# Retention's first three sum steps moved into the last slots of the GDN stage, decay powers made earlier

## The chip, the cores and the metric

The kernel runs on the 8 cores of one Trainium2 chip, one program for all of them. Each core works on one of the 4 samples and one half of its sequence, and no core waits for another. The metric is device time in microseconds, that of the slowest core; lower is better.

## The reference

One layer of a hybrid backbone: modulated RMS norm, one input projection shared by a gated DeltaNet (GDN, 4 heads) and retention (4 heads), norms and gates, one output projection, then a SwiGLU block and a last norm. The part that the change touches is retention's state sums: rotary keys, decay powers, and the sum of keys times values over chunks.

```python
rk = apply_rope(rk.reshape(b, tl, N_HEADS_RET, HEAD_DIM), cos, sin) * (HEAD_DIM ** -0.5)
rv = rv.reshape(b, tl, N_HEADS_RET, HEAD_DIM)
lg = jax.nn.log_sigmoid(ret_decay_logit.astype(f32))
...
zeta = jnp.exp(lg * (CHUNK - 1.0 - pos))
g_chunk = jnp.exp(lg * CHUNK)[..., None]
def step(R, xs):
    q_c, k_c, v_c = xs
    o = jnp.einsum('bhik,bhkv->bhiv', q_c * xi[..., None], R)
    R = g_chunk * R + jnp.einsum('bhjk,bhjv->bhkv', k_c * zeta[..., None], v_c)
    return R, o
```

## The kernel before

Engine programs are written by hand, one per engine (`pe_program` for TensorE, `act_program` ScalarE, `dve_program` VectorE, `pool_program` GpSimd, `sp_program` the SyncE queue), in the order in which each engine runs them, with semaphores between them. On the core that is shown the stages are: norms and head 0's projection (to about 200 us), GDN's four heads (to 880 us), retention for two pairs of heads (to about 1190 us), and the feed-forward part.

**GDN's slots.** `gdn_plan` (line 183) writes a list of slots, 78 for each head and 89 for the last (h 3, `rel` 0 to 88). In a slot TensorE does one level of up to four groups of chunks (inverting a triangular matrix level by level: product, ScalarE copy `Xs`, product, VectorE predicated merge into `yT`), and one step of the recurrence: `y` (`bank<-vtok`, `bank<-Sb`), ScalarE's copy `yb`, the state product, VectorE's `Sb`. In the last head a step falls on the slots whose `rel` is 1 or 2 modulo 3, from slot 64 on, and ends with slot 86; its output product follows a slot later (`bank<-yb,qkr`), so slot 87 holds the last. `pe_modulate` puts pieces of another product (`bank<-kT,scv`, `bank<-vtok,scv`) into slots 8 to 71 of the last head. After slot 75 no new group starts, and the slots get emptier.

**The tail of the last head.** `pe_gdn` (line 947) then waits for the last group, does `pe_sumproj` for sum steps 0 and 1 and four `pe_tail`: transposes of `ysc` (VectorE's normalised and gated output), each copied out by ScalarE (`act_tail_y`) before the next. Then `end_of` is a barrier over the five engines. Behind it `sp_program` loads `rpos` (written into `kqT`) and GpSimd loads `rwq`.

**Retention's sums.** A sum step u takes two chunks: u 0 is the context, 1 to 8 the far chunks, 9 to 16 the core's own. `pe_sumproj(p, u)` makes keys (16 products of 256 columns with `rwk`) and values (16 more) in four blocks of 8; VectorE rotates the keys (`dve_sumrope`, four operations into `rts`, with the tables `cs_sb` that GpSimd loads in slot 73); GpSimd puts them together (`kn`) and scales them by the decay powers (`kd`, with `kds` and `kfs`); ScalarE copies the values (`vring`); TensorE multiplies the two (`bank<-vring,kd`). For u of 2 and more the keys wait for the rotation of u-2 and the values for the copy of u-2. Behind the barrier ScalarE first makes the powers: `lgc` in two activations, a VectorE multiplication, then `kds`, `kfs`, `gC`; VectorE waits for `gC` before its first rotation. Later, in `act_sums` (line 1647), ScalarE does `act_decays(u-3)` just ahead of the values' copy of u, for u 3 to 6, and the first of these waits for `rpos`.

Of the kernel before, what the change touches and what calls it, by code (L numbers as in the profile page):

```python
# [205 lines left out]
def build():  # L206
# [26 lines left out]
    with top:  # L233
# [90 lines left out]
        rwq = SB(esE, "rwq", [128, 8, 512], BF16)  # L324
        lgc = SB(esE, "lgc", [128, 8], F32)
        Dsum = SB(esE, "Dsum", [128, 4, 128], F32)
        arow = SB(esE, "arow", [128, 2, 4, 128], F32)
        kds = SB(esE, "kds", [128, 2, 2, 2, 2], F32)
        kfs = SB(esE, "kfs", [128, 2, 16, 2], F32)
        gC = SB(esE, "gC", [128, 12], F32)  # L330
        kown = SB(esE, "kown", [128, NOWN, 2, 128], BF16); vown = SB(esE, "vown", [128, NOWN, 2, 128], BF16)
        S0b = SB(esE, "S0b", [128, NOWN, 2, 128], BF16)
        rts = [SB(esE, "rts%d" % i, [128, 4, 2, 2, 64], F32) for i in range(2)]
# [3 lines left out]
        kd = [SB(esE, "kd%d" % i, [128, 2, 2, 128], BF16) for i in range(3)]  # L337
        kd1 = SB(esE, "kdr", [128, 2, 2, 128], BF16)
# [13 lines left out]
        rst = [SB(esE, "rst%d" % i, [128, 4, 4], F32) for i in range(2)]  # L352
        esE.close()
# [126 lines left out]
        NS = len(sums)  # L480
        outs = list(range(OWN1 - 2, OWN0 - 1, -2))
# [354 lines left out]
        def pe_tail(pe, h, g):  # L836
# [250 lines left out]

        def pe_sumproj(pe, p, u):
            kind, c0 = sums[u]
            if u >= 2:  # L1090
                pe.wait_ge(*r_rot.at(p, u - 2))
            else:
                pe.wait_ge(*d_rwk.at(p))
                if p:
                    pe.wait_ge(*r_qrot.at(p - 1, NO - 2 + u))
            for j in range(2):
                for k in range(8):
                    m = pe.matmul(banks[u % 2][:, j * 256:(j + 1) * 256], hT[:, k, (c0 + j) * 128:(c0 + j + 1) * 128], rwk[:, k, 0:256], k == 0, k == 7)
            m.then_inc(*r_k.up((p, u)))
            if u >= 2:  # L1100
                pe.wait_ge(*r_vt.at(p, u - 2))
            elif p:
                pe.wait_ge(*r_zs.at(p - 1, NO - 2 + u))
            for j in range(2):
                for k in range(8):
                    m = pe.matmul(banks[2 + u % 2][:, j * 256:(j + 1) * 256], hT[:, k, (c0 + j) * 128:(c0 + j + 1) * 128], rwk[:, k, 256:512], k == 0, k == 7)
            m.then_inc(*r_v.up((p, u)))

        def pe_sums(pe, p):
            for u in range(2, NS + 2):  # L1110
# [217 lines left out]
        def act_program(act):  # L1328
# [5 lines left out]

            act.activation(lgc[:], rowf[:, RO_RL:RO_RL + 8], AF.Exp, scale=-1.0).then_inc(*rc_act.up("e"))
            act.wait_ge(*rc_act.at("e"))
            act.activation(lgc[:], lgc[:], AF.Ln, bias=1.0).then_inc(*rc_act.up("l"))
            act.wait_ge(*rc_dve.at("lg"))
            for hh in range(4):
                for d in range(2):  # L1340
                    lg = lgc[:, d * 4 + hh:d * 4 + hh + 1]
                    act.activation(kds[:, d, hh // 2, :, hh % 2], csmf[:, 2 + d:3 + d].to_broadcast([128, 2]), AF.Exp, scale=lg)
                lg = lgc[:, 4 + hh:5 + hh]
                act.activation(kfs[:, hh // 2, :, hh % 2], csmf[:, 8:24], AF.Exp, scale=lg).then_inc(*rc_act.up(("kd", hh)))
            act.activation(gC[:, 0:8], lgc[:], AF.Exp, scale=float(C))
            act.activation(gC[:, 8:12], lgc[:, 4:8], AF.Exp, scale=float(C * 16)).then_inc(*rc_act.up("gC"))
# [290 lines left out]

        def act_decays(act, hh):
# [8 lines left out]
        def act_sums(act, p):  # L1647
            for u in range(NS + 2):
                if p == 0 and 3 <= u < 7:
                    act_decays(act, u - 3)  # L1650
                if u < NS:
                    kind, c0 = sums[u]
                    if kind == "own":
                        if p and c0 == OWN0:
                            act.wait_ge(*r_o.at(p - 1, NO - 1))
                        dst = vown[:, c0 - OWN0:c0 - OWN0 + 2, :, :]
                    else:
                        if p and u < 3:
                            act.wait_ge(*r_sum.at(p - 1, NO - 1))
                            act.wait_ge(*r_yp.at(p - 1, NO - 1))  # L1660
                        dst = vn[u % 3]
                    act.wait_ge(*r_v.at(p, u))
# [1052 lines left out]
```

## Time and profile before

| | us |
|---|---|
| time, median of 3 runs | 1720.45 (1720.04 to 1720.99) |
| the profiled execution's own time | 1732.41 |
| span of its slowest core (core 6) | 1730.9 |
| spans of the other cores | 1705.3 to 1724.6 |
| TensorE busy, core 6 | 1562.8 (90% of the span) |
| VectorE, ScalarE, GpSimd busy | 1005.1, 784.6, 614.0 |

The span runs from a core's first to its last instruction. The profiled execution is one execution; its time is 12 us over the median of the timed runs, and its cores 6 and 7 have a lower mean granted clock (0.948 and 0.950) than the other six (0.964 to 0.972). TensorE's busy time counts pipelined products up to a modelled end.

### The profile page before, as it was taken

How to read it: one execution, taken by the hardware profiler on the slowest of the kernel's cores; microseconds unless marked ns; L12 is line 12 of the kernel's file. 1: busy time of each engine (PE TensorE's matmuls, PEld its weight loads, DVE VectorE, ACT ScalarE, POOL GpSimd, SP SyncE). 2: the span in 40 equal slices, each digit the busy share in tenths (PEclk: the TensorE clock that was granted, in tenths of full speed). 3: DMA queues.
4: the chain of work that ended last, by engine and by line, in shares of the span. 5: the costliest groups of instructions: out<-in, count | busy, mean ns of one | idle time of the engine just before them, and what ended most of it. 6: DMA issues, size and time to landing. Idle time of an engine off the chain costs nothing. (4 is left out here: it accounts for less than half of the span.)

```text
span 1730.9 us, 35485 instructions; the slowest of 8 cores (1705.3 to 1730.9 us)
## 1 busy us (share of the span) xinstructions
PE 1562.8 (90%) x14019; PEld 992.3 (57%) x14174; DVE 1005.1 (58%) x2568; ACT 784.6 (45%) x2199; POOL 614.0 (35%) x843
## 2 busy tenths in 40 slices
PE   6698899999999998998979989876989999999998
PEld 1465576667666766556658767763434444444443
DVE  0584678987898789756844683795443232232222
ACT  0563456665666566443542471375331352351211
POOL 1131554454445444323335666672210121121110
PEclk9799999999999998999978878998999999999999
DMA  9861001000100000336320211334999787796791
GB/s 269 248 151 13 8 8 14 8 2 8 14 8 2 2 9 26 98 102 152 92 29 1 26 25 42 106 50 98 193 202 177 122 114 129 122 115 104 108 112 49
DMA packets 155685, 136.67 MB, mean 79 GB/s; under 512 B 22272, under 2 KB 138624, under 8 KB 155520
## 3 DMA queue, kind: packets, MB, share of 16 engines
q0 software_dynamic: 117808, 55.68, 27.2%
q1 hardware_dynamic: 37712, 78.70, 13.9%
q8 instruction: 114, 1.87, 0.4%
q14 instruction: 51, 0.42, 0.1%
HBM read 181.65 MB, written 8.39 MB: 110 GB/s over the span
## 5 line engine op out<-in xcount | busy, mean ns | idle before, releaser
L138 DVE CAST_PREDICATED yT<-lm,bank 128x256 bf16<-128x256 uint8 (+1 forms) x728 | 281.1, 408 | 118.4 <-PE bank L107 116.4
L107 PE MATMUL bank<-yT,hT 128*128 128x512 bf16 x1379 | 308.3, 381 | 10.4 <-DMA hT<-w_fi 6.8
L107 PEld LDWEIGHTS bank<-yT,hT 128*128 128x128 bf16 x1408 | 137.6, 98 | 175.0 <-issue 14.5
L147 POOL DMA_DIRECT2D hT<-w_fi x88 | 77.9, 890 | 403.2 <-PE bank L107 403.2
L107 PE MATMUL bank<-hT,wqk 128*128 128x512 bf16 (+2 forms) x670 | 184.7, 366 | 3.0 <-DVE kT L132 0.8
L107 PEld LDWEIGHTS bank<-yT,Xs 128*128 128x128 bf16 x1248 | 106.2, 98 | 101.7 <-ACT Xs L116 58.0
L116 ACT CAST Xs<-bank 128x128 bf16<-128x128 f32 x624 | 143.6, 271 | 43.9 <-PE bank L107 39.3
L107 PE MATMUL bank<-yT,Xs 128*128 128x64 bf16 x1248 | 146.3, 195 | 14.0 <-ACT Xs L116 12.9
L113 ACT ACTIVATE sg<-bank 128x512 bf16<-128x512 f32 x88 | 52.6, 598 | 221.9 <-PE bank L107 221.7
L107 PE MATMUL bank<-rwk,hT 128*128 128x256 bf16 x1088 | 144.9, 300 | 5.6 <-DVE rts L122 5.6
L122 DVE TENSOR_TENSOR hT<-bank,sg 128x512 bf16<-128x512 f32 x64 | 44.2, 691 | 173.8 <-PE bank L107 146.8
L107 PE MATMUL bank<-yT,Mn 128*128 128x64 bf16 x1248 | 126.5, 196 | 12.8 <-DVE yT L138 4.2
L107 PEld LDWEIGHTS bank<-rwk,hT 128*128 128x128 bf16 x1088 | 115.3, 107 | 27.1 <-DVE rts L122 5.7
L116 ACT CAST yT<-bank 128x256 bf16<-128x256 f32 (+2 forms) x188 | 86.4, 460 | 90.0 <-PE bank L107 88.2
L107 PE MATMUL bank<-Xs,yT 128*128 128x64 bf16 x1040 | 123.9, 194 | 0.0
L107 PE MATMUL bank<-wfo,hT 128*128 128x512 bf16 x502 | 115.0, 379 | 0.5
L107 PEld LDWEIGHTS bank<-yT,Mn 128*128 128x128 bf16 x1248 | 82.5, 99 | 50.5 <-DVE yT L138 32.1
L122 DVE TENSOR_TENSOR rts<-bank,cs_sb 128x256 f32<-128x256 f32 x200 | 70.6, 415 | 64.2 <-PE bank L107 61.3
L122 POOL TENSOR_TENSOR Ks<-ktg,neG 128x256 bf16<-128x256 bf16 x104 | 63.7, 612 | 108.1 <-DVE ktg L119 103.4
L107 PE MATMUL bank<-yT,g 128*128 128x512 bf16 (+2 forms) x361 | 94.9, 380 | 3.8 <-DVE zs L132 2.3
L113 ACT ACT_TABLE_LOAD x72 | 92.4, 1283 | 7.5 <-PE bank L107 5.3
L107 PEld LDWEIGHTS bank<-Xs,yT 128*128 128x128 bf16 x1040 | 80.5, 99 | 24.9
(249 smaller groups left out, 3378.1 us busy)
## 6 DMA issues: line engine op xcount, KB each, us to landing
hT<-w_fi POOLq DMA_DIRECT2D x88, 512.0 KB, 8.5
xt<-xs SPq DMA_DIRECT2D x34, 512.0 KB, 9.4
ob<-w_fo SPq DMA_DIRECT2D x22, 512.0 KB, 7.9
hT<-ada_w SPq DMA_DIRECT2D x8, 1024.0 KB, 16.5
kT<-ada_w SPq DMA_DIRECT2D x8, 1024.0 KB, 6.2
vtok<-ada_w SPq DMA_DIRECT2D x8, 1024.0 KB, 6.3
out<-ob SPq DMA_DIRECT2D x16, 512.0 KB, 2.8
wqk<-w_in POOLq DMA_DIRECT2D x16, 256.0 KB, 6.0
```

What stands on the lines that cost most here:

```text
L107: return self.carry(self.real.matmul(out, lhsT, rhs, start=start, stop=stop)) if self.real else Nothing()
L113: return self.carry(self.real.activation(out, in_, func, **kw)) if self.real else Nothing()
L116: return self.carry(self.real.copy(out, in_)) if self.real else Nothing()
L122: return self.carry(self.real.tensor_tensor(out, a, b, op)) if self.real else Nothing()
L138: return self.carry(self.real.copy_predicated(out, mask, data)) if self.real else Nothing()
L147: return self.real.dma_start(out=out, in_=in_)
```

## The change

- TensorE does the twelve blocks of sum steps 0, 1 and 2 one at a time at the end of twelve slots of the last head: keys behind slots 72, 73, 79, 80, 84 and 85 (table `UK`), values behind 74, 75, 81, 82, 86 and 87 (`UV`). Behind the slots it does step 3, two tails, step 4 and two tails.
- VectorE's rotations of steps 0, 1, 2 stand behind slots 77, 82 and 87 (`UR`), that of step 3 between the tails. ScalarE's copies of the values stand behind slots 77, 83, 88 (`UT`). GpSimd's part stands behind slots 79 and 84 and behind the last (`UP`).
- ScalarE makes `lgc` in slot 11, VectorE negates it in slot 16, the powers follow in slots 50, 53, 56 and 59 (`HH`) of the last head.
- Behind the barrier `pe_sums` starts its projections with u 5, VectorE with 4, ScalarE and GpSimd with 3.
- Three of the moved steps write to other banks (`kbank`, `vbank`), with waits of their own, and buffers in SBUF change places so that the early ones lie where the GDN stage no longer reads.

```diff
+        UK = {72: (0, 0), 73: (0, 1), 79: (1, 0), 80: (1, 1), 84: (2, 0), 85: (2, 1)}
+        UV = {74: (0, 0), 75: (0, 1), 81: (1, 0), 82: (1, 1), 86: (2, 0), 87: (2, 1)}
+        UR = {77: 0, 82: 1, 87: 2}
+        UT = {77: 0, 83: 1, 88: 2}
+        UP = {79: 0, 84: 1}
+        HH = {50: 0, 53: 1, 56: 2, 59: 3}
...
         def pe_gdn(pe):
             for sl in plan:
                 (pe_slot0, pe_slot1, pe_slot2)[sl["rel"] % 3](pe, sl)
-            pe.wait_ge(*wt_ok.at(4 * NG - 1))
-            for u in range(2):
-                pe_sumproj(pe, 0, u)
-            for g in range(4):
-                pe_tail(pe, 3, g)
+                if sl["h"] == 3 and sl["rel"] in UK:
+                    pe_sumkeys(pe, 0, *UK[sl["rel"]])
+                if sl["h"] == 3 and sl["rel"] in UV:
+                    pe_sumvalues(pe, 0, *UV[sl["rel"]])
+            pe_sumproj(pe, 0, 3)
+            pe_tail(pe, 3, 0)
+            pe_tail(pe, 3, 1)
+            pe_sumproj(pe, 0, 4)
+            pe_tail(pe, 3, 2)
+            pe_tail(pe, 3, 3)
...
+        def kbank(p, u):
+            return banks[6] if (p, u) == (0, 0) else banks[u % 2]
+        def vbank(p, u):
+            return banks[(7, 0)[u]] if p == 0 and u < 2 else banks[2 + u % 2]
...
+        def pe_sumkeys(pe, p, u, j):
+            kind, c0 = sums[u]
+            if j == 0:
+                if p == 0 and u == 0:
+                    pe.wait_ge(*d_rwk.at(p))
+                    pe.wait_ge(*z_ok.at(3, 3))
+                elif p == 0 and u == 1:
+                    pe.wait_ge(*wt_ok.at(4 * NG - 3))
+                elif p == 0 and u == 2:
+                    pe.wait_ge(*r_vt.at(0, 1))
+                elif u >= 2:
+                    pe.wait_ge(*r_rot.at(p, u - 2))
...
+            for k in range(8):
+                m = pe.matmul(kbank(p, u)[:, j * 256:(j + 1) * 256], hT[:, k, (c0 + j) * 128:(c0 + j + 1) * 128], rwk[:, k, 0:256], k == 0, k == 7)
+            if j == 1:
+                m.then_inc(*r_k.up((p, u)))
...
         def act_gdn(act):
...
                     act_modulate(act, sl["rel"])
+                    if sl["rel"] == 11:
+                        act_rates(act)
+                    if sl["rel"] in HH:
+                        act_powers(act, HH[sl["rel"]])
+                    if sl["rel"] in UT:
+                        act_sumvalues(act, 0, UT[sl["rel"]])
...
         def dve_gdn(dve):
...
+                    if sl["rel"] in UR:
+                        dve_sumrope(dve, 0, UR[sl["rel"]])
...
+            dve_tail_y(dve, 3, 1)
+            dve_sumrope(dve, 0, 3)
+            dve_tail_y(dve, 3, 2)
...
         def pool_gdn(pool):
...
+                if sl["h"] == 3 and sl["rel"] in UP:
+                    pool_sum(pool, 0, UP[sl["rel"]])
+            pool_sum(pool, 0, 2)
```

Where the instructions stand, engine by engine; a row is line, operation, output and inputs, shape, and a count where it repeats. First TensorE in slots 84 to 87, before:

```order
L107 MATMUL bank<-yb,qkr 128x128
L107 MATMUL bank<-yT,Ks 128x128 x2
L107 MATMUL bank<-vtok,yT 128x128
L107 MATMUL bank<-Sb,yT 128x128 x2
L107 MATMUL bank<-yb,yT 128x128
L107 MATMUL bank<-vtok,yT 128x128
L107 MATMUL bank<-Sb,yT 128x128 x2
L107 MATMUL bank<-yb,qkr 128x128 x2
```

and of the changed kernel:

```order
L107 MATMUL bank<-yb,qkr 128x128
L107 MATMUL bank<-yT,Ks 128x128 x2
L107 MATMUL bank<-rwk,hT 128x256 x8
L107 MATMUL bank<-vtok,yT 128x128
L107 MATMUL bank<-Sb,yT 128x128 x2
L107 MATMUL bank<-yb,yT 128x128
L107 MATMUL bank<-rwk,hT 128x256 x8
L107 MATMUL bank<-vtok,yT 128x128
L107 MATMUL bank<-Sb,yT 128x128 x2
L107 MATMUL bank<-yb,qkr 128x128
L107 MATMUL bank<-rwk,hT 128x256 x8
L107 MATMUL bank<-yb,qkr 128x128
```

A block of eight products with `rwk` now stands behind each of these slots: in front of the recurrence's `bank<-vtok,yT` in two of them, in front of the output product `bank<-yb,qkr` in one, and behind the last one.

Next TensorE from the end of the slots through the barrier, before:

```order
L107 MATMUL bank<-rwk,hT 128x256 x64
L110 MATMUL bank<-idb,ysc 128x128 x16
L107 MATMUL bank<-rwk,hT 128x256 x32
L107 MATMUL bank<-vring,kd 128x128 x4
L107 MATMUL bank<-vring,kdr 128x128 x4
L107 MATMUL bank<-rwk,hT 128x256 x32
```

and of the changed kernel (the first row holds the block of slot 87 and step 3):

```order
L107 MATMUL bank<-rwk,hT 128x256 x40
L110 MATMUL bank<-idb,ysc 128x128 x8
L107 MATMUL bank<-rwk,hT 128x256 x32
L110 MATMUL bank<-idb,ysc 128x128 x8
L107 MATMUL bank<-vring,kd 128x128 x4
L107 MATMUL bank<-vring,kdr 128x128 x4
L107 MATMUL bank<-vring,kd 128x128 x8
L107 MATMUL bank<-rwk,hT 128x256 x32
```

The first projection behind the barrier was that of step 2 and is now that of step 5; the products of `vring` and `kd` for three steps run ahead of it in one piece.

Last ScalarE from the tail's copies on, before:

```order
L116 COPY yT<-bank 128x512 x4
L113 ACTIVATE lgc<-rowf 128x8
L113 ACTIVATE lgc<-lgc 128x8
L113 ACTIVATE kds<-csmf,lgc 128x2 x2
L113 ACTIVATE kfs<-csmf,lgc 128x16
```

and of the changed kernel:

```order
L113 ACTIVATE junk,oss<-oacc 128x128 x2
L116 CAST vring<-bank 128x512
L113 ACTIVATE oss<-oss 128x16 x2
L116 COPY yT<-bank 128x512 x4
L116 CAST S0b<-S0f 128x256
L113 ACTIVATE of<-cstf,lgc 128x128
L113 ACTIVATE arow<-kqT,lgc 128x128
L113 ACTIVATE of<-cstf,lgc 128x128
L113 ACTIVATE arow<-kqT,lgc 128x128
L116 CAST vring<-bank 128x512
```

The rates and powers (`lgc`, `kds`, `kfs`, `gC`) no longer stand between the last tail and the sums. One `vring` copy stands ahead of the tail's `oss`, and `of`/`arow`, which read what `rpos` brings, are now second in line behind the barrier.

## Rows read from the trace of the kernel before

**Rows 1.** The cores: span and mean granted TensorE clock.

```profile
core 1: 1715.8 us, clock 0.964
...
core 6: 1730.9 us, clock 0.948
```

**Rows 2.** Windows of core 6: length, busy per engine, PEclk, DMA share, GB/s.

```profile
860.00:865.00 5.00, 3.97 (x54) 2.55 (x52) 4.22 (x16) 3.52 (x16) 2.10 (x5) 1.00 1.04 194
...
870.00:875.00 5.00, 3.94 (x34) 2.26 (x33) 2.99 (x11) 2.77 (x14) 0.90 (x2) 0.50 0.00 0
...
908.00:912.00 4.00, 4.00 (x35) 3.34 (x34) 0.95 (x4) 1.76 (x5) 2.44 (x3) 0.81 0.00 0
```

**Rows 3.** Timeline of core 6, end of the GDN stage: start, length, engine, operation.

```profile
879.87 0.29 PE L107 MATMUL bank<-yb,qkr 128*128 128x128 bf16 x1 [0.39 <-DVE oacc L122]
...
879.95 9.76 PE L107 MATMUL bank<-rwk,hT 128*128 128x256 bf16 x64
...
881.48 1.28 ACT L113 ACT_TABLE_LOAD   x1
...
883.83 2.19 DVE L132 SCALAR_TENSOR_TENSOR ysc<-oacc,oss,zs 128x128 bf16<-128x128 f32 x8
...
891.75 0.40 PE L110 MATMUL bank<-idb,ysc 128*128 128x128 bf16 x4 [0.68 <-ACT yT L116]
```

**Rows 4.** Timeline of core 6, around the barrier and the first sum steps.

```profile
893.94 0.34 SPq L147 DMA_DIRECT2D kqT<-cst  x1
...
897.31 2.74 DVE L122 TENSOR_TENSOR rts<-bank,cs_sb 128x256 f32<-128x256 f32 x8 [2.71 <-ACT gC L113]
...
898.79 5.39 PE L107 MATMUL bank<-rwk,hT 128*128 128x256 bf16 x32 [5.57 <-DVE rts L122]
...
904.22 0.59 ACT L116 CAST vring<-bank 128x512 bf16<-128x512 f32 x1 [6.04 <-PE bank L107]
...
906.40 0.40 ACT L113 ACTIVATE of<-cstf,lgc 128x128 f32<-128x128 f32 x1
...
907.29 0.39 ACT L113 ACTIVATE arow<-kqT,lgc 128x128 f32<-128x128 f32 x1
...
917.76 2.54 PE L107 MATMUL bank<-rwk,hT 128*128 128x256 bf16 x18
```

**Rows 5.** Timeline of core 1, TensorE, the same place.

```profile
878.10 0.29 PE L107 MATMUL bank<-yb,qkr 128*128 128x128 bf16 x1 [0.39 <-DVE oacc L122]
...
913.49 3.66 PE L107 MATMUL bank<-rwk,hT 128*128 128x256 bf16 x32
```

**Rows 6.** Timeline of core 6, ScalarE: yb of slots 67, 70, 73, 76.

```profile
843.33 0.27 ACT L116 CAST yb<-bank 128x128 bf16<-128x128 f32 x1 [0.63 <-PE bank L107]
...
850.43 0.27 ACT L116 CAST yb<-bank 128x128 bf16<-128x128 f32 x1 [0.72 <-PE bank L107]
...
856.65 0.27 ACT L116 CAST yb<-bank 128x128 bf16<-128x128 f32 x1 [0.26 <-PE bank L107]
...
862.15 0.27 ACT L116 CAST yb<-bank 128x128 bf16<-128x128 f32 x1 [0.26 <-PE bank L107]
```

**Rows 7.** Timeline of core 6, TensorE: a modulation piece; first products of slots.

```profile
843.88 0.65 PE L107 MATMUL bank<-kT,scv 128*128 128x256 f32 x2
...
868.97 0.29 PE L107 MATMUL bank<-vtok,yT 128*128 128x128 bf16 x1
...
878.88 0.29 PE L107 MATMUL bank<-vtok,yT 128*128 128x128 bf16 x1 [0.44 <-DVE Sb L132]
```

**Rows 8.** Timeline of core 6: VectorE in slot 78, ScalarE in slot 60.

```profile
867.32 0.78 DVE L138 CAST_PREDICATED yT<-lm,bank 128x256 bf16<-128x256 uint8 x2 [0.78 <-PE bank L107]
...
827.86 0.37 ACT L116 CAST yT<-bank 128x256 bf16<-128x256 f32 x1 [1.45 <-PE bank L107]
```

**Rows 9.** Timeline of core 6: GpSimd after the first rotation.

```profile
898.82 1.41 POOL L122 TENSOR_TENSOR kn<-rts 128x256 bf16<-128x256 f32 x2 [2.53 <-DVE rts L122]
```

**Rows 10.** DMA issues: tile, queue, count, KB, median us to landing.

```profile
kqT<-cst SPq DMA_DIRECT2D x1, 128.0 KB, 3.6
```

More of the change, by code:

```diff
@@ L323, in build @@
         cs_sb = SB(esE, "cs_sb", [128, NCH, 128], BF16)
-        rwq = SB(esE, "rwq", [128, 8, 512], BF16)
+        rts = [SB(esE, "rts%d" % i, [128, 4, 2, 2, 64], F32) for i in range(2)]
         lgc = SB(esE, "lgc", [128, 8], F32)
-        Dsum = SB(esE, "Dsum", [128, 4, 128], F32)
-        arow = SB(esE, "arow", [128, 2, 4, 128], F32)
         kds = SB(esE, "kds", [128, 2, 2, 2, 2], F32)
         kfs = SB(esE, "kfs", [128, 2, 16, 2], F32)
[L330 to L333, printed above, removed]
+        gC = SB(esE, "gC", [128, 12], F32); SB(esE, "gap0", [128, 24], F32)
         kn = SB(esE, "kn", [128, 2, 2, 128], BF16)
@@ L336, in build @@
         vn = [vring[:, i, :].rearrange("p (j h x) -> p j h x", j=2, h=2) for i in range(3)]
-        kd = [SB(esE, "kd%d" % i, [128, 2, 2, 128], BF16) for i in range(3)]
-        kd1 = SB(esE, "kdr", [128, 2, 2, 128], BF16)
+        rwq = SB(esE, "rwq", [128, 8, 512], BF16)
+        Dsum = SB(esE, "Dsum", [128, 4, 128], F32)
+        arow = SB(esE, "arow", [128, 2, 4, 128], F32)
+        kown = SB(esE, "kown", [128, NOWN, 2, 128], BF16); vown = SB(esE, "vown", [128, NOWN, 2, 128], BF16)
+        S0b = SB(esE, "S0b", [128, NOWN, 2, 128], BF16)
         S0f = [SB(esE, "S0f%d" % i, [128, 2, 128], F32) for i in range(2)]
@@ L352, in build @@
         rst = [SB(esE, "rst%d" % i, [128, 4, 4], F32) for i in range(2)]
+        SB(esE, "gap1", [128, 384], F32)
+        kd = [SB(esE, "kd%d" % i, [128, 2, 2, 128], BF16) for i in range(3)]
+        kd1 = SB(esE, "kdr", [128, 2, 2, 128], BF16)
         esE.close()
@@ L847, in pe_tail @@
             else:
-                pe.wait_ge(*z_ok.at(3, 3))
+                pe.wait_ge(*r_rot.at(0, 0))
             for j in range(4):
@@ new lines, in pe_sumvalues @@
+        def pe_sumvalues(pe, p, u, j):
+            kind, c0 = sums[u]
+            if j == 0:
+                if p == 0 and u == 0:
+                    pe.wait_ge(*grow.at(15))
+                elif p == 0 and u < 4:
+                    pe.wait_ge(*wt_ok.at(4 * NG - (4, 2, 1)[u - 1]))
+                elif u >= 2:
+                    pe.wait_ge(*r_vt.at(p, u - 2))
+                else:
+                    pe.wait_ge(*r_zs.at(p - 1, NO - 2 + u))
+            for k in range(8):
+                m = pe.matmul(vbank(p, u)[:, j * 256:(j + 1) * 256], hT[:, k, (c0 + j) * 128:(c0 + j + 1) * 128], rwk[:, k, 256:512], k == 0, k == 7)
+            if j == 1:
+                m.then_inc(*r_v.up((p, u)))
@@ L1333, in act_program @@
             end_of(act, 1)
[L1335 to L1346, printed above, removed]
             for p in range(2):
@@ L1650, in act_sums @@
                     act_decays(act, u - 3)
[L1651 to L1662, printed above, removed]
-                    act.copy(dst.rearrange("p j h x -> p (j h x)"), banks[2 + u % 2][:, :]).then_inc(*r_vt.up((p, u)))
+                if u < NS and (p or u >= 3):
+                    act_sumvalues(act, p, u)
                 n = u - 2
@@ L2051, in dve_gdn @@
             dve_tail_f(dve, 3)
-            for g in range(4):
-                dve_tail_y(dve, 3, g)
+            dve_tail_y(dve, 3, 0)
+            dve_tail_y(dve, 3, 1)
+            dve_sumrope(dve, 0, 3)
+            dve_tail_y(dve, 3, 2)
+            dve_tail_y(dve, 3, 3)
         def dve_scores(dve, N, g):
@@ L2511, in pool_sums @@
+        def pool_sums(pool, p):
+            for u in range(0 if p else 3, NS):
+                pool_sum(pool, p, u)
             if p == 0:
```

120 lines of the change are left out of this document (69 added, 51 removed).

## The prediction

> **What bounds the kernel now.** I read the table of cores first, then windows around the end of the GDN stage, then the timeline there. The table shows cores of one program 15 us apart: core 6, which carries the rows, took 1730.9 us and core 1 took 1715.8 [rows 1]. The profiled execution took 1732.41 us, the timed runs had a median of 1720.45, which lies nearer to core 1 and the 1.5 us around a span. So I work the sum out on core 6 and hold it against core 1.
>
> The timeline shows three pieces. In the last slots TensorE waits for VectorE and ScalarE (0.39 us ahead of the last output product [rows 3]): the chain from product to copy to product sets the pace. After the last output product at 879.87 TensorE does steps 0 and 1 in 9.76 us, and the tail's VectorE work is ready well before that: `ysc` starts at 883.83 [rows 3]. Then come four tails, the barrier, and TensorE idles 5.57 us until the first rotations, which stood 2.71 us behind `gC` [rows 4]. From there TensorE is the bound: a sum step is 32 products, the next follows almost at once. Step 6 starts at 917.76 on core 6 [rows 4]. On core 1 a step takes 3.66 us, and step 6 starts at 913.49 [rows 5]. I use the start of step 6 as the mark, since all that comes later runs in the old order and has no fixed date: what is won there is won at the end.
>
> From the last output product to the mark it is now 917.76 - 879.87 = 37.9 us on core 6 and 913.49 - 878.10 = 35.4 on core 1.
>
> **The same stretch after the change.** Times count from the last output product. One block (slot 87) takes a quarter of a step, 3.66 / 4 = 0.92 us [rows 5], step 3 another 3.66: TensorE is free at 4.6. `ysc` started 883.83 - 879.87 = 3.96 behind that product; now a copy of values, 0.59 us [rows 4], stands ahead of the table load on ScalarE, so 4.55. The rotation of step 2 on VectorE (half of 2.74 us for two steps [rows 4]) lies beside that copy and the table load of 1.28 us [rows 3]. Four of the eight `ysc` (half of 2.19) are there at 5.65, which is later than TensorE: the first tail starts at 5.65. A tail with its wait for ScalarE is 0.40 + 0.68 = 1.08 us [rows 3]; two end at 7.8 with the copy, but TensorE goes on to step 4 behind the second transposes at 6.8 and ends it at 10.45. The rotation of step 3 and the other `ysc` fit beside it. Two more tails end at 12.6, and the barrier opens.
>
> Behind it a wait takes the place of the old one. The load of `rpos` starts there, as it does now (893.94), and lands 3.6 us later [rows 4, 10]: 16.25. ScalarE's four activations `of`, `arow` take 1.3 us (906.40 to the end of the one at 907.29 [rows 4]), and only behind them comes the copy of step 3's values, 0.59: 18.1. The values of step 5 wait for that copy. TensorE meanwhile has done the three products of `vring` and `kd` (about 0.9 us) and step 5's keys (1.8), and idles some 2.6 us. Queued behind that wait is everything on TensorE. The values take 1.8 and one state product 0.2: step 6 starts at 20.2. GpSimd's two loads of `rwq` and its part of step 3 (`kn` 1.41 us [rows 9] and `kd` of about one more) end before the values are there, so they are hidden by the same wait.
>
> So the stretch shrinks by 35.4 - 20.2 = 15.2 us on core 1. On core 6 the clock in the sum steps is 0.81 [rows 2], the new values take 0.4 longer, and it shrinks by 37.9 - 20.6 = 17.3.
>
> **What the slots pay.** Eleven blocks stand before the last output product, 11 x 0.92 = 10.1 us of TensorE at its full clock. Were every block paid in full, that is 10.1. The other end comes from pieces that stood in like slots: up to slot 71 each slot holds two modulation pieces of 0.65 us [rows 7], 3.9 us in three slots, and three slots took 850.43 - 843.33 = 7.10 us with them and 862.15 - 856.65 = 5.50 without [rows 6]. Of 3.9 us, 1.60 showed, a share of 0.41, which gives 4.1 us. Those pieces stood in the middle of a slot, where TensorE waited for ScalarE. The blocks stand at its end, where the next slot's product sometimes follows with no wait (868.97 [rows 7]) and sometimes after one of 0.39 (879.87 [rows 3]). I take 5.5, nearer to the measured share than to the full price, since VectorE's merges run beside the blocks.
>
> Three rotations of 1.4 us come on top. That behind slot 77 meets 0.78 us of idle VectorE in slot 78 [rows 8] and costs 0.6; that behind slot 82 holds up an output sum and with it the state product, but the block there is paid at the same time, 0.4; the third is hidden as said. GpSimd's part of step 0, `kn` 1.41 and two scalings of about 1 us each, sits ahead of one output addition; it starts in slot 78, where that engine has nothing to do, so nothing; uncovered it would hold ScalarE's squares by 2 us. The powers are worked out in slots 50 to 59, where ScalarE waits 1.45 us for TensorE ahead of its next copy [rows 8]; a group of them is about 0.6 us, nothing. Uncovered they would be 2.5. `cs_sb` is loaded from slot 73 on and must land by slot 77; four blocks stand between, which gives it time. Sum for the slots: 6.5 us, between 4 and 12.
>
> **The sum.** On core 1: 15.2 - 6.5 = 8.7 us gained; on core 6: 17.3 - 6.5 = 10.8, which would make its 1732.41 into 1721.6. For the median I take 9, as it lies nearer to core 1: 1720.45 - 9 = 1711.4. Its own range, with the slots between 4 and 12: 3.2 to 13.3 gained, 1707 to 1717.
>
> **The clock, a rule against the rows.** The granted clock was 1.00 at 860 to 865 and 0.50 (1.2 GHz) at 870 to 875, after the modulation pieces had ended and the groups had thinned out [rows 2]. The two steps that then ran took 9.76 us against 2 x 3.66 = 7.3 [rows 3, 5]. The sum above uses the full clock for the tail. The Trainium skill (TensorE: Matmul & The Clock Gate, Part 1: The HAM clock gate) says that the throttled clock is the default and that activity releases it. By that rule the blocks would keep the higher clock through the last slots, which the falling clock in these rows agrees with but does not show.
>
> **The rivals.**
> 1. The clock stays at 2.4 GHz in slots 79 to 87 and the slots themselves get faster. For it: the blocks double the products of these slots. Against: three slots took 5.50 us at full clock already, so their pace is mostly other engines'. It takes the slots' bill to about 3: gain 12.2, 1708.2.
> 2. The blocks are paid in full, since the recurrence stands right behind them: 10.1 + 2 = 12 for the slots, gain 3.2, 1717.2.
> 3. `rpos` lands late, since `rwq` loads beside it. It does so now too, at 3.6 us. Another 4 to 5 us of idle TensorE would give a gain of 4, 1716.4.
> 4. Slower. Core 6 ran its sum steps at 0.81 of the clock [rows 2], core 1 in 3.66 us a step, and core 6 ended 15.1 us later [rows 1]. If the busier stretch brings that lower clock to the slowest core for longer, each run pays up to 15.1 for it. It decides from the point where more than 9 of these 15.1 are added; all of it gives 1720.45 - 9 + 15.1 = 1726.6. For it: two cores have it in this one execution. Against: the sum steps are as dense as before, and only the 15 us before them get denser. 
>
> That the change does nothing is no rival: the 5.57 us wait loses its cause.
>
> **How the numbers follow.** Forecast 0.49, rival 1 0.17, rival 2 0.16, rival 3 0.08, rival 4 0.10. A measurement of this kernel tells about 0.2% (3.4 us) from no change. Faster than that are the forecast, rival 1, most of rival 3 and a quarter of rival 2: 0.76. Rival 2's rest and a little of 3 and 4 are no change: 0.15. Slower: 0.09. The range takes rivals 1 to 3 with their bounds, and leaves out rival 4: 1707 to 1718.
>
> **What would show it.** Right: the last output product about 6.5 us later than at 879.87 against the slots before 72; step 6 about 20 us behind it instead of 37.9; no idle of 5.57 us at the barrier but one of 2.6 ahead of the values of step 5, released by the `vring` copy. Three slots from 79 on at some 7 us. Wrong: the slots longer by 10 or more, a long wait for `rts` or for GpSimd's `kd` behind the barrier, or PEclk at 0.81 where it was 1.00.

## The result and the profile after

| | before | after |
|---|---|---|
| time, median of 16 runs each, us | 1721.38 | 1716.34 |
| ratio after to before, 95% interval | | 0.9966 (0.9958 to 0.9975) |
| the profiled execution: own time, slowest core's span | 1732.41, 1730.9 | 1714.57, 1713.0 |

The change gains 0.34%, some 5.8 us, with an interval (4.3 to 7.2 us) that leaves no change out and also the 9 us that were forecast. Runs that a chip's slower state disturbed are left out of all ratios. The table of cores after (span in us, mean granted TensorE clock); core 0 is now the slowest:

```profile
core 0: 1713.0 us, clock 0.967
core 1: 1710.6 us, clock 0.967
core 3: 1703.3 us, clock 0.972
core 6: 1711.0 us, clock 0.969
```

No core has the 0.948 that core 6 had before. The prediction also cites core 5 of before for its clock of 0.966; its row is not in [rows 1], so it stands here:

```profile
core 5: 1710.7 us, clock 0.966
```

A difference of two single spans says little here, since spans within one kernel differ by 10 us and more. So I use two other measures. One is three stretches of the trace, as means over the cores whose clock is at least 0.96: *slots*, from ScalarE's `yb` copy of slot 70 to the last output product (`bank<-yb,qkr`); *sums*, from there to the first product of an own chunk (`bank<-vown,kd`, step 9); *rest of retention*, from there to the first product of its output projection. The other is the mean span of all cores with a clock of at least 0.96 in all executions of a kernel (44 to 237 of them), against the same of the kernel before on the same chip.

| | before | after | after, second chip | forecast |
|---|---|---|---|---|
| slots | 29.6 (29.4 to 29.7) | 37.2 (36.5 to 38.9) | 36.7 (36.4 to 37.2) | +6.5 |
| sums | 57.5 (56.6 to 57.8) | 43.6 (41.7 to 44.6) | 43.0 (41.7 to 45.8) | -15.2 |
| rest of retention | 225.6 (225.3 to 227.2) | 226.9 (226.1 to 227.6) | 227.0 (226.1 to 228.2) | 0 |
| together | 312.7 | 307.7 | 306.6 | -8.7 |

In brackets stand the lowest and the highest core. The mean of the two is 5.5 us under before, and the mean span on the second chip went from 1714.2 to 1708.4, which is 5.8: the three stretches hold all of the gain.

**The slots after.** The copies `yb` of slots 70, 73, 76, 79, 82 and 85 on core 0 (start in us, duration, idle before and what ended it):

```profile
852.53 0.27 ACT L116 CAST yb<-bank 128x128 bf16<-128x128 f32 x1 [0.73 <-PE bank L107]
859.63 0.27 ACT L116 CAST yb<-bank 128x128 bf16<-128x128 f32 x1 [1.14 <-PE bank L107]
866.79 0.27 ACT L116 CAST yb<-bank 128x128 bf16<-128x128 f32 x1 [1.14 <-PE bank L107]
872.60 0.27 ACT L116 CAST yb<-bank 128x128 bf16<-128x128 f32 x1 [0.85 <-PE bank L107]
880.51 0.27 ACT L116 CAST yb<-bank 128x128 bf16<-128x128 f32 x1 [1.42 <-PE bank L107]
886.19 0.27 ACT L116 CAST yb<-bank 128x128 bf16<-128x128 f32 x1 [0.67 <-PE bank L107]
```

Slots 73 to 76 take 7.16 us, where the kernel before took 5.50 ([rows 6], its last two rows): the blocks of step 0. Slots 76 to 79 have none and take 5.81. Then 79 to 82 take 7.91, against 5.29 before on core 1, and this is where the cores part: 9.29 on core 1. Its blocks of step 1 and the windows there (busy us of each engine, the last three numbers being PEclk, DMA share, GB/s):

```profile
867.88 1.90 PE L107 MATMUL bank<-rwk,hT 128*128 128x256 bf16 x8
871.25 1.90 PE L107 MATMUL bank<-rwk,hT 128*128 128x256 bf16 x8
874.12 1.04 PE L107 MATMUL bank<-rwk,hT 128*128 128x256 bf16 x8
```
```profile
core 1: us, PE busy (x) PEld busy (x) DVE busy (x) ACT busy (x) POOL busy (x), PEclk, DMA share, GB/s
860.00:865.00 5.00, 3.88 (x53) 2.67 (x50) 4.29 (x15) 3.15 (x14) 1.60 (x3) 1.00 0.04 8
867.00:872.00 5.00, 4.71 (x38) 3.52 (x39) 2.60 (x9) 2.09 (x10) 3.69 (x5) 0.50 0.02 3
875.00:880.00 5.00, 2.86 (x34) 2.19 (x32) 3.52 (x12) 2.57 (x11) 0.45 (x1) 1.00 0.00 0
```

A block of 8 products takes 1.04 us at PEclk 1.00 (2.4 GHz) and 1.90 at 0.50 (1.2 GHz). The clock still falls in the last slots, as in [rows 2], but it comes back within 7 us. Before, core 1 still had 0.50 at the end of them:

```profile
875.00:880.00 5.00, 3.31 (x19) 2.09 (x19) 1.42 (x6) 2.84 (x12) 1.36 (x3) 0.50 0.00 0
```

**The tail after**, timeline of core 0; [rows 3] and [rows 4] are its counterpart:

```profile
889.02 0.22 PE L107 MATMUL bank<-yb,qkr 128*128 128x128 bf16 x1
889.08 4.53 PE L107 MATMUL bank<-rwk,hT 128*128 128x256 bf16 x40
891.02 1.28 ACT L113 ACT_TABLE_LOAD   x1
892.52 1.04 POOL L122 TENSOR_TENSOR kd<-kn,kfs 128x512 bf16<-128x512 bf16 x1
892.63 0.96 DVE L122 TENSOR_TENSOR oss<-oss,lnkq 128x16 f32<-128x16 f32 x1 [1.66 <-ACT oss L113]
894.15 2.19 DVE L132 SCALAR_TENSOR_TENSOR ysc<-oacc,oss,zs 128x128 bf16<-128x128 f32 x8
895.35 0.40 PE L110 MATMUL bank<-idb,ysc 128*128 128x128 bf16 x4 [1.75 <-DVE ysc L132]
896.26 1.41 DVE L122 TENSOR_TENSOR rts<-bank,cs_sb 128x256 f32<-128x256 f32 x4
896.71 3.66 PE L107 MATMUL bank<-rwk,hT 128*128 128x256 bf16 x32
902.39 0.34 SPq L147 DMA_DIRECT2D kqT<-cst  x1
902.47 0.38 PE L107 MATMUL bank<-vring,kd 128*128 128x128 bf16 x4 [0.80 <-ACTq L153]
903.36 1.91 PE L107 MATMUL bank<-rwk,hT 128*128 128x256 bf16 x16
906.11 0.40 ACT L113 ACTIVATE of<-cstf,lgc 128x128 f32<-128x128 f32 x1 [1.15 <-DMA kqT<-cst]
907.29 0.56 ACT L116 CAST vring<-bank 128x512 bf16<-128x512 f32 x1
907.90 3.59 PE L107 MATMUL bank<-rwk,hT 128*128 128x256 bf16 x16 [2.63 <-ACT vring L116]
```

The 5.57 us of idle TensorE at the barrier are gone and a wait of 2.63 us for the `vring` copy stands ahead of step 5's values, where the prediction put one of 2.6. On core 3 it is shorter, as `rpos` lands in time there:

```profile
901.94 1.92 PE L107 MATMUL bank<-rwk,hT 128*128 128x256 bf16 x16 [1.38 <-ACT vring L116]
```

Two things come later than forecast. The transposes start 6.3 us behind the last output product instead of 5.65, because the add `oss<-oss,lnkq` on VectorE takes 0.96 us and ends when GpSimd's `kd` ends (893.56). On core 6 before, with GpSimd idle beside it, the same add took 0.18:

```profile
883.09 0.18 DVE L122 TENSOR_TENSOR oss<-oss,lnkq 128x16 f32<-128x16 f32 x1 [1.42 <-ACT oss L113]
```

The other is the clock. Step 4 runs partly at half clock on cores 1, 3, 6 and 7; this is core 1:

```profile
892.98 5.32 PE L107 MATMUL bank<-rwk,hT 128*128 128x256 bf16 x32
```

It takes 5.32 us instead of 3.66. Cores 0, 2 and 4 keep the clock there and lose it in the wait of 2.4 to 2.6 us ahead of step 5's values, which then take 3.0 to 3.6 us instead of 1.92 (the row at 907.90). Only core 5 keeps it throughout, with sums of 41.7 us; a fall of the clock costs each of the others 1.7.

**Later in retention**, behind a wait of 2.08 us for GpSimd's `kd` ahead of the query projection (`rwq`), core 1 keeps the clock and core 0 loses it:

```profile
950.04 5.40 PE L107 MATMUL bank<-rwq,hT 128*128 128x256 bf16 x48
955.03 7.07 PE L107 MATMUL bank<-rwq,hT 128*128 128x256 bf16 x48
```

### The profile page after: what moved, and what is told of

Read it like the earlier page. It is cut to its first block and busy times, and to the rows that moved or that the text cites. A ratio compares the mean times of both kernels' runs of the same rounds, so it can differ in the third digit from the quotient of the medians.

```text
span 1713.0 us, 35678 instructions; the slowest of 8 cores (1703.3 to 1713.0 us)
## 1 busy us (share of the span) xinstructions
PE 1550.3 (91%) x14174; PEld 977.9 (57%) x14174; DVE 1006.4 (59%) x2568; ACT 782.1 (46%) x2199; POOL 614.6 (36%) x843
## 5 line engine op out<-in xcount | busy, mean ns | idle before, releaser
L107 PE MATMUL bank<-yT,hT 128*128 128x512 bf16 x1408 | 312.8, 383 | 10.2 <-DMA hT<-w_fi 8.2
L107 PE MATMUL bank<-hT,wqk 128*128 128x512 bf16 (+2 forms) x736 | 199.2, 367 | 0.6 <-DVE kT L132 0.6
L113 ACT ACTIVATE sg<-bank 128x512 bf16<-128x512 f32 x88 | 52.4, 597 | 225.6 <-PE bank L107 225.4
L122 DVE TENSOR_TENSOR hT<-bank,sg 128x512 bf16<-128x512 f32 x64 | 44.2, 691 | 170.6 <-PE bank L107 144.0
L107 PE MATMUL bank<-rwk,hT 128*128 128x256 bf16 x1088 | 129.7, 278 | 2.9 <-ACT vring L116 2.6
L107 PEld LDWEIGHTS bank<-rwk,hT 128*128 128x128 bf16 x1088 | 106.3, 100 | 16.5 <-ACT vring L116 2.9
L107 PE MATMUL bank<-yT,g 128*128 128x512 bf16 (+2 forms) x400 | 103.2, 380 | 0.2
```

The costliest lines, as they stand in the source:

```text
L107: return self.carry(self.real.matmul(out, lhsT, rhs, start=start, stop=stop)) if self.real else Nothing()
L113: return self.carry(self.real.activation(out, in_, func, **kw)) if self.real else Nothing()
L122: return self.carry(self.real.tensor_tensor(out, a, b, op)) if self.real else Nothing()
```

## The experiments

Each was timed in 5 rounds against the kernel before. *Slots* and *sums* are the stretches above, means over the profiled cores with a clock of 0.96 or more, lowest and highest in brackets; *total* adds the rest of retention; the last column is the mean span of such cores in all executions, less that of the kernel before on the same chip. It follows the totals within 1.5 us.

| kernel | median us | ratio to before | slots | sums | total (before 312.7) | mean span |
|---|---|---|---|---|---|---|
| copy first | 1715.50 | 0.9954 (0.9933 to 0.9974) | 37.1 (36.5 to 38.7) | 40.9 (40.7 to 42.4) | 304.5 | -9.0 |
| powers only | 1730.62 | 1.0006 (0.9970 to 1.0041) | 29.7 (29.6 to 29.9) | 54.5 (54.0 to 54.9) | 309.6 | -3.9 |
| blocks halved | 1716.62 | 0.9951 (0.9923 to 0.9980) | 35.4 (34.5 to 37.0) | 43.3 (41.7 to 46.1) | 306.0 | -8.1 |
| clock fill | 1721.28 | 0.9967 (0.9944 to 0.9990) | 36.5 (36.1 to 37.5) | 44.2 (41.7 to 47.3) | 307.8 | -5.6 |
| changed, again | 1715.84 | 0.9956 (0.9933 to 0.9978) | 36.7 (36.4 to 37.2) | 43.0 (41.7 to 45.8) | 306.6 | -5.8 |
| step 0 only | 1717.05 | 0.9969 (0.9933 to 1.0006) | 32.8 (32.8 to 32.8) | 49.8 (49.1 to 50.3) | 308.8 | -4.2 |
| tail order | 1714.01 | 0.9936 (0.9901 to 0.9970) | 37.0 (36.5 to 38.8) | 40.3 (39.9 to 41.1) | 304.0 | -9.6 |
| three edits | 1713.23 | 0.9947 (0.9914 to 0.9980) | 35.7 (34.3 to 37.0) | 39.0 (39.0 to 39.0) | 300.5 | -12.0 |
| no gap | 1712.69 | 0.9938 (0.9921 to 0.9954) | 34.9 (34.9 to 34.9) | 42.0 (40.8 to 42.9) | 304.0 | -9.8 |
| order, places | 1709.64 | 0.9936 (0.9907 to 0.9964) | 34.9 (34.9 to 34.9) | 38.0 (38.0 to 38.0) | 299.6 | -12.5 |
| order, places, halves | 1708.34 | 0.9918 (0.9888 to 0.9949) | 33.4 (33.4 to 33.4) | 38.0 (38.0 to 38.0) | 298.5 | -13.4 |
| order | 1713.68 | 0.9948 (0.9927 to 0.9968) | 36.6 (36.4 to 36.9) | 39.0 (39.0 to 39.0) | 302.3 | -9.6 |

Ratios have intervals of 0.3 to 0.7%, wide beside these differences: between two variants only the stretches and the mean spans tell.

**Copy first.** Does step 5 wait for the decays that stand ahead of the copy?

```diff
-                if p == 0 and 3 <= u < 7:
-                    act_decays(act, u - 3)
                 if u < NS and (p or u >= 3):
                     act_sumvalues(act, p, u)
+                if p == 0 and 3 <= u < 7:
+                    act_decays(act, u - 3)
```

> The changed kernel with one order swapped: behind the barrier ScalarE copies the values of steps 3 to 6 before it makes the decays of the same turn, instead of after. My theory: the 2.63 us that TensorE idled ahead of the values of step 5 (core 0 of the changed kernel) is on the path and is due to the decays waiting for rpos; then step 6 starts about 2.6 us sooner behind the last output product (16 to 18 us instead of 18.8 to 21.3), and the ratio to the kernel before falls from 0.9966 to about 0.9950. Rival: the wait only covered another one (GpSimd's scaled keys of step 3, or the copy of step 4 behind the decays): then the idle time moves by a step and the ratio stays within 0.9961 to 0.9971.

The wait is gone. Core 1 of this kernel:

```profile
900.16 0.38 PE L107 MATMUL bank<-vring,kd 128*128 128x128 bf16 x4 [0.80 <-ACTq L153]
901.05 1.91 PE L107 MATMUL bank<-rwk,hT 128*128 128x256 bf16 x16
902.55 0.58 ACT L116 CAST vring<-bank 128x512 bf16<-128x512 f32 x1
903.18 1.92 PE L107 MATMUL bank<-rwk,hT 128*128 128x256 bf16 x16 [0.22 <-ACT vring L116]
```

TensorE waits 0.22 us, and the sums take 40.7 on seven cores. So the new wait that the prediction named is real: it costs 1.0 us where `rpos` lands in time (41.7 on the best cores of the changed kernel, with 1.38 us of wait). Where it is late the wait itself costs 2.4 (2.63 to 0.22) and the fall of the clock in it another 1.7. Over the eight cores of the first profile that makes some 2.0 of the 2.7 us between the means. The rest can't come from the edit: seven of these cores did step 4 in 3.66 us, in the changed kernel's two profiles four and five of eight, and step 4 stands ahead of the edit.

**Powers only.** The powers stay in slots 11 to 59, all sum steps go back behind the slots: tables `UK`, `UV`, `UR`, `UT`, `UP` have no effect, and banks and waits are those of before.

> The changed kernel with all sum steps put back to where they were before; only the rates and powers stay in slots 11 and 50 to 59, and the buffers stay in their new places. My theory: the powers cost the slots nothing, and the idle time of TensorE at the barrier falls from 5.57 us by the 3.1 us that ScalarE took from the first activation of lgc to the end of gC; ratio 0.9980 (0.9975 to 0.9985). Rival: ScalarE's extra work in slots 50 to 59 shows (2.5 us), or the clock falls as before and gives it back: ratio 0.9995 or more.

Core 5 of this kernel, where TensorE comes out of the barrier:

```profile
891.05 6.36 PE L107 MATMUL bank<-rwk,hT 128*128 128x256 bf16 x32 [2.33 <-DVE rts L122]
897.25 0.39 PE L107 MATMUL bank<-vring,kd 128*128 128x128 bf16 x4
```

The idle time of 5.57 us [rows 4] becomes 2.33 with nothing moved but the powers, the slots stay at 29.7, and the sums take 3.0 us less. So of the 14.2 us that the sums lose, the powers give 3.0, for nothing in the slots, and the moved steps and the tail's order the other 11.2. The step behind the wait takes 6.36 us, as PEclk had fallen to 0.50 in the idle time and stays there to 896.6. It does so before as well (6.38 us on core 1), so 3.2 us less of idle time did not save the clock. The median shows none of this: in 9 of its 12 executions one or more cores had a clock of about 0.95 and set the time (see rival 4 below).

**Blocks halved.** Each block is cut into two times four products, at the two places of a slot where the modulation pieces stood (tables unchanged).

```diff
+            if sl["h"] == 3 and slot in UK:
+                pe_sumkeys(pe, 0, *UK[slot], range(4 * y, 4 * y + 4))
+            if sl["h"] == 3 and slot in UV:
+                pe_sumvalues(pe, 0, *UV[slot], range(4 * y, 4 * y + 4))
```

> The changed kernel with each block of eight products put in two halves of four at the two places in the middle of its slot where the modulation pieces stood, instead of behind the slot. Theory of the share (0.41 of a piece in the middle of a slot showed): the slots from 70 to the last output product take 3 us less than in the changed kernel (some 34 instead of 36.5 to 38.9), ratio 0.9950. Rival, that a block costs the slots the same wherever it stands, since TensorE is in order and the chain goes through it: no change, 36 us or more, ratio 0.9966.

Five cores come to 34.5 to 34.8, three to 36.3 to 37.0: 1.3 to 1.8 us less on average than in the two profiles of the changed kernel. The clock still falls in these slots (half a block at 861.97 took 1.06 us on core 1, later ones 0.60), so this run alone does not say whether filled waits or a cheaper fall of the clock gave the gain.

**Clock fill.** Three blocks of no use, into a bank that is free, behind slots 76, 77 and 78, which had none.

```diff
+                if sl["h"] == 3 and sl["rel"] in (76, 77, 78):
+                    if sl["rel"] == 76:
+                        pe.wait_ge(*wt_ok.at(4 * NG - 4))
+                    for k in range(8):
+                        pe.matmul(banks[0][:, 0:256], hT[:, k, 0:128], rwk[:, k, 0:256], k == 0, k == 7)
```

> The changed kernel with three more blocks of eight products behind slots 76, 77 and 78, which had none; they write a bank that nobody reads at that time, so they do no useful work. Theory: the granted clock falls at about slot 78 since TensorE has little to do in slots 76 to 78, and the blocks behind 79 and 80 then take 1.9 us each instead of 1.04; with the fill the clock stays at 1.00, the blocks behind 79 to 82 take 1.04 each, and the three extra blocks (2.8 us of work) are about paid back: slots 70 to last product 35.5 to 37 us on all cores, ratio 0.9960 to 0.9970. Rival: the clock falls all the same (PEclk near 0.5 in slots 79 and 80), and the extra blocks are paid on top: 39 us or more, ratio 0.9980.

On all eight cores the blocks of step 1 ran at full clock. On six the slots took 36.1 us, with three blocks more in them: the added work was paid by the clock that it kept. On two the clock fell in the last slots (37.5). The sums gained nothing.

**The changed kernel again**, on the chip of the next three.

> The changed kernel, unaltered, on one chip with the three below, as their measure. From its first profile: slot 70 to the last output product 36.5 to 36.9 us on most cores and 38.7 on some, from there to the first own-chunk product 43.4 to 44.6 us. By the theory that nothing here belongs to one execution, the same figures come again, and the mean span of the cores at a clock of 0.96 or more is 7 to 9 us below that of the kernel before. If it were only noise, the stretches would stay and the mean span would move by more than 2 us from its first value, 1708.0.

The stretches come again (the sums from 41.7, a little lower than expected), and the mean span is 1708.4.

**Step 0 only.** Only step 0 stands in the slots; step 1 runs ahead of the tail, step 2 behind the barrier. Steps 3 and 4, which the changed kernel does ahead of the barrier, go behind it too.

```diff
+        UK = {72: (0, 0), 73: (0, 1)}
+        UV = {74: (0, 0), 75: (0, 1)}
...
-            pe_sumproj(pe, 0, 3)
+            pe_sumproj(pe, 0, 1)
             pe_tail(pe, 3, 0)
             pe_tail(pe, 3, 1)
-            pe_sumproj(pe, 0, 4)
```

> Only step 0 stays in the slots; step 1 runs ahead of the tail and step 2 behind the barrier, as steps of the stage before did. Theory (each step's blocks cost their time in the slots partly, and give back all of it and the waits behind the barrier): the slots cost 2.5 us instead of 6.9, since step 0's four blocks run before TensorE's clock falls; the stretch from the last output product to the first own-chunk product gets 9 to 11 us longer (53 to 54), because two steps of 4.5 us and the wait for step 1's key sum behind the barrier come back. Net 5 us slower than the changed kernel. Rival (steps 1 and 2 are not worth their place, since at half clock they cost as much as they save): the stretch gets only 4 to 5 us longer, net nothing.

Measured: slots 3.9 less, sums 6.8 more than in the changed kernel on that chip; the total is 2.2 us over it and the mean span 1.6. Both theories missed: steps 1 and 2 in the slots, together with steps 3 and 4 ahead of the barrier, are worth some 2 us, not 5. As both moved in one edit, this run does not say what each is worth. In the slots the prices part: step 0 costs 3.2 for its four blocks, steps 1 and 2 cost 3.9 to 4.4 for seven.

**Tail order.**

```diff
+            for j in range(2):
+                pe_sumkeys(pe, 0, 4, j)
             pe_tail(pe, 3, 0)
             pe_tail(pe, 3, 1)
-            pe_sumproj(pe, 0, 4)
+            for j in range(2):
+                pe_sumvalues(pe, 0, 4, j)
...
-            dve_sumrope(dve, 0, 3)
             dve_tail_y(dve, 3, 2)
             dve_tail_y(dve, 3, 3)
+            dve_sumrope(dve, 0, 3)
```

> In the tail the keys of step 4 go ahead of the first transposes and its values behind the second, and VectorE rotates step 3's keys behind all its scalings. Theory (the barrier is set by scalings, transposes and copies, which VectorE's 1.41 us rotation delays, while TensorE idles 1.75 us ahead of the first transposes): the third group of transposes comes 1.4 us earlier, the first product behind the barrier lands 12.0 instead of 13.4 us after the last output product, and the first own-chunk product 1.4 us earlier, up to 3 where TensorE's clock no longer falls. Rival (the wait for the positions' transfer sets the start of step 5's values, and moves with nothing but the barrier's queue): the barrier comes earlier but the own-chunk products don't. Second rival: key sums of step 3 come too late on GpSimd, and the gain is 0.

Core 3 of this kernel:

```profile
881.08 6.28 PE L107 MATMUL bank<-rwk,hT 128*128 128x256 bf16 x56
884.52 1.04 POOL L122 TENSOR_TENSOR kd<-kn,kfs 128x512 bf16<-128x512 bf16 x1
884.64 0.95 DVE L122 TENSOR_TENSOR oss<-oss,lnkq 128x16 f32<-128x16 f32 x1 [1.67 <-ACT oss L113]
886.15 4.29 DVE L132 SCALAR_TENSOR_TENSOR ysc<-oacc,oss,zs 128x128 bf16<-128x128 f32 x16
888.72 1.91 PE L107 MATMUL bank<-rwk,hT 128*128 128x256 bf16 x16
892.72 0.38 PE L107 MATMUL bank<-vring,kd 128*128 128x128 bf16 x4 [0.80 <-ACTq L153]
896.91 1.92 PE L107 MATMUL bank<-rwk,hT 128*128 128x256 bf16 x16 [1.38 <-ACT vring L116]
```

The first product behind the barrier stands 11.7 us behind the last output product (881.03), 1.8 earlier than on core 0 above, and step 4's values take 1.91 us for 16 products on every core: full clock. The sums go from 43.0 to 40.3. TensorE now has work in the gap that had brought its clock down, and in no profile with this order (40 cores in five kernels) does the clock fall in the tail.

**Three edits**: copy first, blocks halved, tail order.

> Three edits together: ScalarE's copy ahead of the decays, the blocks halved and placed at the modulation's places in a slot, and the tail's new order. If they add: slot 70 to the last output product 34.6 us (from 36.5), from there to the first own-chunk product 43.4 less 2.7 less 1.4, so 39.3 us; together 6 us less than the changed kernel, a mean core span of about 1702 to 1703. If the gains overlap (the wait for the transfer takes the place of the tail's gain), 4.5 us.

Sums 39.0 on all cores, slots 35.7 on the four cores counted (the others, cores 2, 3, 6 and 7, had a clock of 0.952 to 0.953), and 6.1 us less than the changed kernel in total. Copy first gives 1.3 us on top of the tail order, as long as the clock no longer falls in its wait.

**No gap.** The blocks of steps 1 and 2 only change places, so that of slots 72 to 85 only 76 and 81 have none.

```diff
+        UK = {72: (0, 0), 73: (0, 1), 79: (1, 0), 80: (1, 1), 82: (2, 0), 83: (2, 1)}
+        UV = {74: (0, 0), 75: (0, 1), 77: (1, 0), 78: (1, 1), 84: (2, 0), 85: (2, 1)}
+        UR = {77: 0, 82: 1, 85: 2}
+        UT = {77: 0, 80: 1, 87: 2}
```

> Only the places change: the values of step 1 are projected in slots 77 and 78 ahead of its keys (79 and 80), and step 2's blocks stand in 82 to 85, so that the slots behind step 0 are no longer empty of blocks just ahead of the fall of TensorE's clock. Theory (the clock falls to half in slots 79 and 80 because TensorE waits much of slots 76 to 78; two blocks at half clock and the slower instructions of these slots cost some 2 of the 6.9 us): the slots up to 80 take the same 2.1 us off, no stretch at half clock stands in them, and slot 70 to the last output product is 35 us on all cores, without the cores of 38.7. Rival (the clock falls somewhere in these slots whatever stands in them, as it does in the kernel before, and only meets other instructions): 36.5 to 38.7 as before. The tail keeps 43.4 to 44.6 us.

Core 1 of this kernel, its blocks in slots 78 and 79 and the same windows as above:

```profile
866.72 1.03 PE L107 MATMUL bank<-rwk,hT 128*128 128x256 bf16 x8
869.00 1.04 PE L107 MATMUL bank<-rwk,hT 128*128 128x256 bf16 x8
```
```profile
860.00:865.00 5.00, 4.06 (x58) 3.23 (x59) 4.96 (x18) 2.96 (x13) 1.62 (x4) 1.00 0.00 0
867.00:872.00 5.00, 3.64 (x45) 2.75 (x43) 2.71 (x9) 2.92 (x12) 2.85 (x4) 1.00 0.00 0
875.00:880.00 5.00, 3.51 (x37) 2.79 (x35) 3.14 (x11) 2.14 (x9) 2.96 (x6) 1.00 0.00 0
```

The slots take 34.87 to 34.90 us on all eight cores, where they had been 36.4 to 38.9: what was wide and too dear was the fall of the clock, with the same blocks and rotations. The rival, that it falls somewhere whatever stands there, is out for the slots. In the tail, which kept its order, the clock now fell on six of eight cores (step 4 in 4.9 to 5.3 us).

**Order and places**, **with halves**, and **order** alone: copy first and the tail's order, with and without the new places and the halves.

> ScalarE's copy first, the tail's new order and the new places, without halved blocks. If the edits add: the slots as in the run with the new places alone, the rest 39.0 us as in the run with all three edits, and the mean core span 5 us under the changed kernel's.

> The same with the blocks halved at the modulation's places. If halving saves by filling TensorE's waits within a slot, it gives 1.5 to 2 us in the slots here too; if it only moved the fall of the clock to a cheaper place, nothing here.

> ScalarE's copy first and the tail's new order alone, the blocks as in the changed kernel: slots 36.5 to 38.8 us, last output product to first own-chunk product 39.0 us, which is 4.4 under the least of the changed kernel: 2.7 from the copy and 1.4 to 1.7 from the order. Mean core span 1704.

The edits add. The order gives sums of 38.97 on all cores, the new places 38.03. For that two things had to go: step 2's `kd` on GpSimd ends earlier, so that `ysc` is there sooner, and the block of slot 87 no longer stands ahead of the transposes (48 products in 5.40 us instead of 56 in 6.28). Core 3 with all of them:

```profile
882.33 1.04 POOL L122 TENSOR_TENSOR kd<-kn,kfs 128x512 bf16<-128x512 bf16 x1
883.09 0.32 DVE L122 TENSOR_TENSOR oss<-oss,lnkq 128x16 f32<-128x16 f32 x1 [1.42 <-ACT oss L113]
```

Halving takes another 1.5 us off the slots (33.4) at a clock that stays at 1.00, so it does fill waits within a slot. This version has the lowest time of all: 1708.34, ratio 0.9918 (0.9888 to 0.9949) to before. Its interval lies under that of the changed kernel's first ratio (0.9958 to 0.9975) but overlaps that of its second (0.9933 to 0.9978); what parts them is the mean span, 13.4 us under before against 5.8.

## Why the prediction was right, and where it was off

It said 1711.4 (1707 to 1718) and faster with 0.76; it is 1716.34, and faster. The mechanism held; the size was 3 us too large, a third of what was forecast. The time alone would not show that: the price of rival 3 was 1716.4 and that of rival 2 1717.2, so it takes the stretches to tell them from the forecast. And 0.9 us of the distance to 1711.4 is the kernel before, which was at 1721.38 in these runs and not at 1720.45.

- **The barrier's wait.** Right: 5.57 us of idle lose their cause, and one of 2.6 takes their place ahead of step 5's values. It is 2.63 on core 0 and 1.38 on core 3; with the copy first it is 0.22. Rival 3, a late `rpos`, did not come: ScalarE's `of` starts 2.46 us behind the load on five cores and 3.45 to 3.72 on the other three, where 3.6 was forecast. So the wait of 2.6 holds for three cores, and on five it was taken 1.2 too long.
- **The stretch, -15.2.** Measured -14.2 (43.3, the mean of both profiles, against 57.5). That it is so near is in part luck, as three errors offset each other: the tail starts later than forecast, the wait is mostly shorter, and the clock falls. On the cores whose clock stays up the stretch shrinks by 15.8; its falls take back 1.2 us on the mean of the two profiles and a late `rpos` 0.3. One failed step is the start of the tail: 5.65 was forecast for the first transposes and 6.8 for step 4, and they came at 6.3 and 7.7. GpSimd's part of step 2, which now runs beside the tail, was put at nothing in the sum, without a reason. VectorE's add of 16 columns took 0.18 us before and 0.96 beside `kd`; with `kd` 0.9 us earlier it takes 0.32. This agrees with the Trainium skill (SBUF — State Buffer, Who interferes with whom), which says that a `tensor_tensor` of VectorE with both inputs in SBUF contends with GpSimd's reads, and calls the ports that the two share an exclusive lock.
- **The clock in the tail.** The sum used the full clock for step 4 and for step 5's values, though its own rows showed a fall in thin slots. This is the larger part of what the sums missed: seven of eight cores of the first profile lost 1.7 us, four in step 4 (5.32 instead of 3.66), which TensorE's idle 1.75 us ahead of the transposes and the thin work behind them brought, three in step 5's values. With step 4's keys in that gap all cores keep the clock (sums 39.9 to 41.1).
- **The slots, 6.5.** Measured 7.1 to 7.6. The share of 0.41 of a block's time that would show was too low for step 0: slot 76 comes 14.26 us behind slot 70 (852.53 to 866.79), 2.5 us later than before (850.43 to 862.15 [rows 6]), so at full clock 0.6 of the four blocks' 4.2 us showed. The forecast of three slots from 79 on, some 7 us, holds only on average: 7.91 and 5.68 on core 0, 8.5 and 5.9 as means over the cores. The rule of the Trainium skill that the prediction quotes (TensorE: Matmul & The Clock Gate, Part 1: The HAM clock gate), that activity releases the throttled clock, held: the blocks bring 1.00 back in the last slots, and where no gap stands ahead of them it never leaves. What the prediction did not ask is whether a gap stays between the blocks: slots 76 to 78 had none, the clock fell behind them, and step 1's two blocks took 1.90 us each. Without that gap all twelve blocks cost 5.3.
- **The rest of retention, 0.** "What is won there is won at the end" failed by 1.3 us (225.6 to 226.9). With the powers alone it is 225.4, so it comes with the moved steps. Some 0.8 of it is the clock again, in one place. TensorE waits 2.08 us for GpSimd's `kd`, and the 48 products of `rwq` behind that wait take 5.40 us on some cores and 7.07 on others, as shown above. Before, one of the six cores counted took 7.07, after it five of eight. Why the wait brings the clock down on some cores and not on others is open, and so is the other 0.5.
- **Rivals 1 and 2.** The clock did come back (rival 1), but the slots cost 7, not 3, and even at full clock throughout they cost 5.3 (34.87). Paid in full they would be 12 (rival 2); they are not.
- **Rival 4**, more of the 0.81 clock on the slowest core, did not come. Of the executions that the comparisons use, one with a core under 0.96 was 0 of 21 for the changed kernel and 15 of 64 for the kernel before. But it was 9 of 12 with the powers only, 4 of 11 with order and places and 3 of 10 with the three edits. Nothing that I ran says what sets it off, and it moves a median by up to 15 us. It hid the whole gain of the powers.

## What to carry to other kernels

Work that is moved into slots with free time has three prices: its own, what it shares with another engine, and the clock in the gaps that it leaves. Spread it so that TensorE never has a run of thin slots; here places alone were worth 2 us in the slots and made all cores equal there. When one wait is removed, look at what is next in line on each engine: two reorderings of instructions that cost nothing gave another 4 us. And where a program ends on the slowest of eight cores, measure a small change by stretches and by the mean of undisturbed cores, since the median hides it.

## What the hardware showed that I had not expected

- Fifteen blocks, three of them without use (clock fill), ran on six of eight cores in no more time than the twelve alone: 36.1 against 36.4 to 38.9 us, since a block costs 1.04 us at 2.4 GHz and 1.90 at 1.2 GHz.
- A VectorE add over 16 columns took five times as long (0.96 us instead of 0.18) because GpSimd was scaling keys beside it.
- With the gaps in the slots and in the tail filled (order and places), eight cores ran the slots within 0.03 us of each other, and the sums within 0.02.
- A wait of 2.08 us at the same place of the program cost some cores 1.7 us more than others, by the clock alone.
